# A last expert with its own order, x turned inside the branches, and four transfers moved from ScalarE to SyncE

### What does this kernel compute?

```python
def hier_moe(h, ...):            # combine: weight of each token for each expert, 2 of 16 nonzero
    for e in range(N_EXPERTS):   # 16 experts, D_EXPERT = 512
        a = jax.nn.silu(t @ w_gate[e]) * (t @ w_up[e])
        y = y + combine[:, e:e + 1] * (a @ w_down[e])

def first_block(x, ...):
    x = mixer_sublayer(x, ...)
    x = x + hier_moe(rmsnorm(x, ln2_g), ...)
    return rmsnorm(x, final_g)

def hybrid_layer(x, tbl, ...):
    x = x + 0.5 * swiglu(rms_norm(x, ffn1_norm), ffn1_w_in, ffn1_w_out)
    h = rms_norm(x, mix_norm)
    proj = h @ w_mix_in
    o_a = banded_attention(q_a, k_a, v_a, tbl[:, :8], 128, sinks_a)     # bias by distance
    kv_c = compress_kv(..., cmp_pos, cmp_w1, cmp_b1, cmp_w2, cmp_b2)    # the compressed path
    o_cmp, o_sel = nsa_cmp_sel(q_b, k_c, v_c, k_s, v_s, tbl_b)
    o_win = banded_attention(q_b, k_w, v_w, tbl_b, 512, None)
    x = x + mix @ w_mix_out
    x = x + 0.5 * swiglu(rms_norm(x, ffn2_norm), ffn2_w_in, ffn2_w_out)
```

### What was edited?

The last expert leaves the loop early on all three engines and has an order of its own: ScalarE does its Silu and `a_few` ahead of the second half of the expert before, VectorE its gated product and `aT_few_lo` around the halves of that expert, and TensorE goes between the two experts' halves. `turn_sums`, inside both branches, turns each half of x as soon as `down_added` says that it is summed; `x_half` goes and `x_final` counts for both. The two transfers for the compressed path and the two for the bias tables are issued by SyncE behind the loads of the first feed-forward and ahead of those of the mixing input.

```diff
--- before.py
+++ after.py
@@ -480,6 +480,13 @@
                 load(u + 4, w2_[c0:c0 + 256, :].rearrange("(k p) n -> p k n", p=P), k=2)
 
             ffn(U_FFN1, "ffn1_w_in_2", "ffn1_w_out_2")
+            sp.wait_ge(tok_ready, 8)
+            sp.dma_start(cmp_w1, a["cmp_w1_2"][0].rearrange("k (pp q) h -> q k pp h", q=P)).then_inc(cmp_in, 16)
+            sp.dma_start(cmp_w2, a["cmp_w2_2"][0].rearrange("k q d -> q k d")).then_inc(cmp_in, 16)
+            sp.wait_ge(bias_stored, 32)
+            for n in range(2):
+                sp.dma_start(bias_t[:, n], bass.AP(bias_rows, n * HEADS * REL_W, [[1, P], [REL_W, HEADS], [1, S]])).then_inc(bias_in, 16)
+
             def mix_load(u):
                 g, kh = MIX_ORDER[(u - U_MIX) // 2], (u - U_MIX) % 2
                 load(u, unit_src(a["w_mix_in_2"][0], 512 * kh, 512 * g))
@@ -779,6 +786,9 @@
                     pickT_out(e)
                     if e:
                         y_out(e - 1, 0)
+                    if e == N_EXP - 1:
+                        break
+                    if e:
                         split_hi(s + 7)
                     silu_few(e)
                     if e:
@@ -788,6 +798,11 @@
                     if e:
                         split_hi(s + 8)
                     a_few(e)
+                silu_few(N_EXP - 1)
+                split_hi(U_FFN1 - 1)
+                a_few(N_EXP - 1)
+                y_out(N_EXP - 2, 1)
+                split_hi(U_FFN1)
                 y_out(N_EXP - 1, 0)
                 y_out(N_EXP - 1, 1)
 
@@ -804,11 +819,6 @@
             rms(2)
             split_hi(U_FFN1 + 3)
             rms(3)
-            act.dma_start(cmp_w1, a["cmp_w1_2"][0].rearrange("k (pp q) h -> q k pp h", q=P)).then_inc(cmp_in, 16)
-            act.dma_start(cmp_w2, a["cmp_w2_2"][0].rearrange("k q d -> q k d")).then_inc(cmp_in, 16)
-            act.wait_ge(bias_stored, 32)
-            for n in range(2):
-                act.dma_start(bias_t[:, n], bass.AP(bias_rows, n * HEADS * REL_W, [[1, P], [REL_W, HEADS], [1, S]])).then_inc(bias_in, 16)
 
             def ffn(u0, c0, posts):
                 u = chunks(u0, c0, FFN_FULL, posts)
@@ -1401,15 +1413,22 @@
                     aT_few_lo(e)
                     if e == 0:
                         pick_of(8, N_EXP)
+                gated_few(N_EXP - 1)
+                y_out_lo(N_EXP - 2, 0)
+                aT_few_lo(N_EXP - 1)
+                y_out_lo(N_EXP - 2, 1)
+                slot_w_out(N_EXP - 1)
+                split_lo(U_FFN1 - 1)
                 y_out_lo(N_EXP - 1, 0)
+                split_lo(U_FFN1)
                 y_out_lo(N_EXP - 1, 1)
                 dve.tensor_copy(sc[:, 10:12], sc[:, 0:2]).then_inc(down_added, 4 * N_EXP)
                 for half in range(2):
                     cs = slice(512 * half, 512 * half + 512)
                     dve.wait_ge(y_used, 2 * (N_EXP - 1) + half + 1)
                     dve.tensor_tensor(x[:, :, cs], ps[:, 4 + 2 * half:6 + 2 * half, :], x[:, :, cs], ALU.add).then_inc(down_added, 2)
-                    dve.wait_ge(down_added, adds + 2 * half + 2)
-                    x_half()
+                dve.wait_ge(down_added, adds + 4)
+                x_final()
 
             def all_experts():
 
@@ -2163,17 +2182,27 @@
                     fold_rows(up_rows, 4 * SLOTS)
                     if e:
                         down_few(e - 1, 1)
+                    if e == N_EXP - 1:
+                        break
+                    if e:
                         pe.wait_ge(y_half_lo, 2 * e - 1)
                     if e < N_EXP - 4:
                         pe.wait_ge(gath_set, KT + 2 * e + 1)
                         gather(KT + 2 * e + 1)
                     if e:
                         scatter(e - 1, 0)
+                scatter(N_EXP - 2, 0)
+                down_few(N_EXP - 1, 0)
                 scatter(N_EXP - 2, 1)
-                down_few(N_EXP - 1, 0)
                 down_few(N_EXP - 1, 1)
                 scatter(N_EXP - 1, 0)
                 scatter(N_EXP - 1, 1)
+
+            def turn_sums():
+
+                for half in range(2):
+                    pe.wait_ge(down_added, adds + 2 * half + 2)
+                    transpose_cols(x, ident, (2 * half, 2 * half + 1), ENTRY_BANKS)
 
             adds = 4 + 4 * (N_EXP - 1)
             count()
@@ -2181,13 +2210,12 @@
             is_few = pe.value_load(few_i[0:1, 0:1], min_val=0, max_val=1)
             with pe.If(is_few > 0):
                 few_experts()
+                turn_sums()
             with pe.Else():
                 pe.wait_ge(h2_lo_set, 2)
                 u = chunks(U_MOE, 0, N_EXP, 4)
                 last_down(u, N_EXP - 1, adds)
-            for half in range(2):
-                pe.wait_ge(tok_ready, 7 + half)
-                transpose_cols(x, ident, (2 * half, 2 * half + 1), ENTRY_BANKS)
+                turn_sums()
 
             def narrow(u, banks):
 
```

### What did one profiled run look like?

The page is one execution under the profiler, slowest core; times in us unless marked ns, Lnnn a source line. Parts: engine busy times, 40 slices in busy tenths (PEclk is TensorE's granted clock), DMA queues, the critical chain, the costliest instruction groups (busy, mean ns, idle before and its releaser), DMA issues.

```text
span 1107.5 us, 13659 instructions
## 1 busy us (share of the span) xinstructions
PE 1033.0 (93%) x5255; PEld 861.3 (78%) x5255; DVE 732.7 (66%) x802; ACT 611.5 (55%) x695; POOL 52.3 (5%) x46
## 2 busy tenths in 40 slices
PE   4999999997899999999779999999988798999998
PEld 3788788777778787777568888888877686888887
DVE  4523784677899999999655555567284655556655
ACT  5386433437898989988544443436352435444341
POOL 0011451010000000000000000000000000000000
PEclk8999999996999999999899999999887899999999
DMA  8833344362899999999687555545220124655521
GB/s 283 286 111 118 115 153 141 109 213 87 317 375 371 359 377 376 375 375 387 248 263 232 190 187 178 204 153 182 85 76 1 38 79 149 191 189 189 189 76 38
DMA packets 117023, 223.32 MB, mean 202 GB/s; under 512 B 6426, under 2 KB 12713, under 8 KB 116970
## 3 DMA queue, kind: packets, MB, share of 16 engines
q1 hardware_dynamic: 112862, 216.77, 56.7%
q10 hardware_dynamic: 3724, 4.57, 1.4%
q0 software_dynamic: 384, 1.24, 0.3%
HBM read 221.49 MB, written 1.07 MB: 201 GB/s over the span
## 4 chain that ended last, share of the span: by engine, by line
PE 78%; DVE 11%; ACT 5%; issue 3%; ACTq 1%; DMA 0%; DVEq 0%
PE ps L1802 17%; PE ps L1804 17%; PE ps L1803 17%; PE ps L2077 6%; PE ps L2078 6%; DVE w_lo L947 5%; ACT w_hi L526 4%; PE ps L2118 2%; PE ps L2319 1%; PE ps L2088 1%; PE ps L1948 1%; PE ps L2101 1%; DVE y_lo L1378 1%; PE ps L2032 1%; PE ps L2282 1%
## 5 line engine op out<-in xcount | busy, mean ns | idle before, releaser
L947 DVE TENSOR_TENSOR w_lo<-w_raw,w_hi 128x2048 fp32r<-128x2048 f32 x204 | 466.3, 2289 | 162.7 <-ACT w_hi L526 161.0
L526 ACT ACTIVATE w_hi<-w_raw 128x2048 fp32r<-128x2048 f32 x204 | 390.1, 1915 | 197.3 <-PE ps L1804 193.4
L1802 PE MATMUL ps<-w_hi,h_hi 128*128 128x512 f32 (+1 forms) x720 | 281.3, 391 | 12.1 <-DVE h_lo L974 7.2
L1803 PE MATMUL ps<-w_lo,h_hi 128*128 128x512 f32 (+1 forms) x720 | 276.1, 384 | 0.0
L1804 PE MATMUL ps<-w_hi,h_lo 128*128 128x512 f32 (+1 forms) x720 | 276.0, 383 | 0.0
L1802 PEld LDWEIGHTS ps<-w_hi,h_hi 128*128 128x128 f32 x720 | 137.3, 191 | 41.5 <-issue 6.3
L1804 PEld LDWEIGHTS ps<-w_hi,h_lo 128*128 128x128 f32 x720 | 136.9, 190 | 26.8
L1803 PEld LDWEIGHTS ps<-w_lo,h_hi 128*128 128x128 f32 x720 | 137.3, 191 | 24.7
L1802 PE MATMUL ps<-w_hi,aT_hi 128*128 128x512 f32 x176 | 68.9, 391 | 0.0
L1804 PE MATMUL ps<-w_hi,aT_lo 128*128 128x512 f32 x176 | 68.5, 389 | 0.0
L1803 PE MATMUL ps<-w_lo,aT_hi 128*128 128x512 f32 x176 | 68.5, 389 | 0.0
(11 more groups left out here) (338 smaller groups left out, 1298.9 us busy)
## 6 DMA issues: line engine op xcount, KB each, us to landing
w_raw<-in_ffn_w_in SPq DMA_DIRECT2D x44, 1024.0 KB, 5.1
w_raw<-in_w_exp_gate SPq DMA_DIRECT2D x32, 1024.0 KB, 7.3
w_raw<-in_w_exp_up SPq DMA_DIRECT2D x32, 1024.0 KB, 7.0
w_raw<-in_w_exp_down SPq DMA_DIRECT2D x32, 1024.0 KB, 7.4
w_raw<-in_w_in SPq DMA_DIRECT2D x22, 1024.0 KB, 5.5
w_raw<-in_ffn_w_out SPq DMA_DIRECT2D x22, 1024.0 KB, 5.0
w_raw<-in_w_mix_in SPq DMA_DIRECT2D x8, 1024.0 KB, 5.3
w_raw<-in_w_out SPq DMA_DIRECT2D x4, 1024.0 KB, 5.3
```

The lines of the kernel that those rows point to most:

```text
L526: act.activation(w_hi[:, u % SPLIT, :], w_raw[:, u % RAW, :], ACT.Copy).then_inc(hi_ready, 1)
L947: dve.tensor_tensor(w_lo[:, u % SPLIT, :], w_raw[:, u % RAW, :], w_hi[:, u % SPLIT, :], ALU.subtract).then_inc(lo_ready, 1)
L1802: pe.matmul(out, hi, w_h, start=first, stop=False)
L1803: pe.matmul(out, hi, w_l, start=False, stop=False)
```

### How fast was the old version?

| | us |
|---|---|
| three runs | 1100.66, 1102.92, 1107.02 |
| profiled execution: time, span | 1109.5, 1107.5 |
| TensorE matmul busy over the span | 1033.0 (93%) |
| VectorE busy | 732.7 (66%) |
| ScalarE busy | 611.5 (55%) |
| TensorE busy of 26.0 us at 500 to 526 (experts), granted clock | 25.48, 1.00 |
| TensorE busy of 23.0 us at 526 to 549 (last expert), granted clock | 16.03, 0.85 |
| TensorE busy of 18.0 us at 564 to 582 (first chunk of the feed-forward), granted clock | 11.69, 0.86 |
| TensorE busy of 28.0 us at 582 to 610 | 28.00 |
| SyncE issues the last three loads of the first feed-forward | 688.72 to 699.46 |
| SyncE issues the first load of the mixing input | 704.53 |
| queue of ScalarE, all its transfers | 4.57 MB |

### What was expected?

The prediction took TensorE to bound the kernel nearly everywhere, so its idle at the two places was the whole gain: 1102.9 - 7 - 5.5 = 1090.4 us, given as 1090.5, range 1085 to 1096.5.

### What happened to the run time?

The edit saved 1.1% of the run time.

| | before | after |
|---|---|---|
| median (runs), us | 1104.97 (1100.66 to 1113.03, 4 runs) | 1095.22 (1092.6 to 1097.09, 4 runs) |
| profiled execution: span, mean granted clock | 1107.5, 0.961 | 1092.0, 0.975 |

The ratio is 0.9887, 95% interval 0.9841 to 0.9932: about 12.5 us faster by the ratio; the two medians are 9.75 us apart.

What follows compares the result with a forecast made beforehand.

Steps and rivals of the forecast that it cites:

- The transfers: First feed-forward chunk: without ScalarE's issuing, TensorE's 6.3 us wait loses 4.9 us, full-clock transposes 0.6 more: 5.5 us.
- The seam from the last expert to the feed-forward: Last expert to first feed-forward: its start moves from 551.97 to about 545, 7 us, about 2 hanging on the clock.
- The part on the last expert: Last expert's down matmuls: with its activations put first, they start at about 533 instead of 537.34.
- The wait of about 1 us: Last expert's seam: the second half waits about 1 us for its own weight split.
- the turning of x no longer passes the end of the branch: Ahead of the first feed-forward: x turned inside the branches, where TensorE had waited 2.52 us for x.
- SyncE, forecast harmless: Mixing-input loads: transfers take SyncE 8.8 us, later loads shift some 12, off the path; otherwise 1103 us in all.

### Why was the prediction right, and where it was not?

The forecast was 1090.5 us in 1085 to 1096.5, from 1102.9 and so faster by 12.5 us; measured were 1095.22 us, 4.7 above the forecast and inside the range, and a ratio of 0.9887, again 12.5 us. The direction and both places were right; that the gain fits to the tenth is luck, as the last points show. The main cause of the gain is that ScalarE no longer issues the four transfers ahead of the first Silu: with that alone the kernel took 1098.72 us against 1109.69 (ratio 0.991, 0.9876 to 0.9944), and TensorE's wait in the feed-forward's first chunk went from 6.31 to 1.56 us. The second is the last expert's order: alone 1101.58 us, ratio 0.9946 (0.9912 to 0.9981). These two ratios add up to more than the whole change gave; part of each is clock and not work, as said at the end. The turning inside the branches alone changed nothing (0.9996, 0.9955 to 1.0036).

- **The transfers, forecast 5.5 us.** ScalarE's Silu stood behind the issuing of them, and TensorE behind the Silu. Right in mechanism and size: with the transfers alone the first chunk fell from 30.45 to 24.60 us, 5.85 less, of which the wait is 4.75 and the transposes behind it, now at full clock, 0.77 (forecast 4.9 and 0.6). In the whole change it fell only to 27.17, 3.28 less, since its first matmuls ran at half clock. With x turned after the branch instead, the turns had the half clock and the chunk took 24.78 us.
- **The seam from the last expert to the feed-forward, forecast 7 us.** It gave 5.69, from 23.70 to 18.01. The part on the last expert held: its down matmuls start 4.66 us after the last fold (531.86 less 527.20; forecast about 4.7) and at full clock. The wait of about 1 us that the forecast had for the second half's weight split did not come, as the other expert's scatter stands between the two halves.
- **The step that failed** is "the turning of x no longer passes the end of the branch", which was to take away the 2.52 us of idle ahead of the turns. True of the turning; but the feed-forward behind it passes the end of the branch in its place, and TensorE idles 3.26 us there with no releaser. So with the new order and the transfers moved, the new place gains 2.60 us before the feed-forward (18.01 against 20.61 with x turned outside), the first chunk after the idle starts at half clock and loses 2.39, and 0.2 us are left.
- **Why leaving the branch costs 2.2 to 5 us.** TensorE waits for a block of code. In all eight kernels traced a packet of code comes at the end of the branch and TensorE goes on 1.4 to 1.6 us after it has landed. With few weights in flight the packet starts as the last matmul ends, and the idle is 2.24 to 2.54 us. Two kernels that left the branch with the weights streaming got it 2.2 and 2.5 us later and idled 4.77 and 5.03 us. With the loads held back, the code block was the only packet in its 2 us and the idle fell from 5.03 to 2.52 us, in the kernel with order and transfers and x turned outside. The cost moved rather than went, since TensorE then stood 2.01 us one matmul into the feed-forward: the next packet of code came 3.7 us after TensorE had gone on, behind the weights now let go, and 0.7 us after it without the hold. By the Trainium skill, "Runtime: NRT & Kernel Launch", section "Instruction fetch mechanics", such a fetch stops the engine at a taken branch, and the trace agrees: the code packet comes ahead of each restart. That it waits behind the weights is what the held loads show.
- **SyncE, forecast harmless.** Right: issuing took it 10.65 us, not 8.8, the first load behind the transfers was issued 5.9 us later, not some 12, and the stretch from the last feed-forward loads to the first `w_mix_out` load stayed at 70.0 us.
- **The total fits better than its terms, by luck.** Forecast 7 + 5.5 = 12.5; the two places gave 5.69 + 3.28 = 8.97 us in the profiled executions. The rest of the 15.5 us between them lies mostly in the attention, whose code is the same: 149.28 us at granted clock 0.87 before, 144.43 at 0.89 after. The forecast had no term for that. Nor is it shown to be the change's: with the turning alone, which gained nothing, the attention took 143.38 us.

How much of the measured 12.5 us is such clock was not settled. Of 25 later runs of the kernel before, 9 took 1100.46 to 1105.25 us at a mean granted clock of 0.969 to 0.974, and 16 took 1108.98 to 1115.09 at 0.959 to 0.966. With the turning alone 5 of 10 were above 1108. With the order alone or the transfers alone none of 20 was above 1106.4, and none of four of the whole change above 1097.1. The fastest runs, 1100.46 and 1092.6, are 7.9 us apart, near the 8.97 of the two places. Against 1103.30 us, the median of the nine, the transfers alone were 4.6 us faster, the order alone 1.7 and the whole change 8.1; over the two places together their traces gave 6.4, 2.0 and 9.0. From these figures my estimate is that 8 to 9 us are what the change does at its two places, and that the rest of the 12.5 is the lower clock in 16 of the 25 runs. Why some kernels meet the lower clock in the attention more often than others was not tried.

### What carries over to other kernels?

An engine that computes on the critical path should not issue transfers that nobody needs yet: 8.8 us of issuing on ScalarE cost 5.5 us of TensorE, and on SyncE's queue, ahead of loads that run far in advance, nothing. Work moved across the end of a branch does not take the branch's cost with it; look at what now stands directly behind it, and at the clock of the matmuls after the idle. And before a sum is called right, compare the stretches that the change touches with those that it does not.

### What was not expected of the hardware?

- Leaving a branch stopped TensorE for 2.24 to 2.93 us with few or no weights in flight, 3.26 us in the whole change, and 4.77 and 5.03 us with the queues full; one packet of code (0.02 MB) came ahead of the restart, and ended 1.4 to 1.6 us before it in all eight traces.
- After an idle of 3.26 us the feed-forward's first matmuls ran at 1.2 GHz, 0.63 us each in place of 0.39. The chunk took 27.17 us, and 24.78 where 3.3 us of turns, at half clock themselves, came between the idle and its start.
- The same code in the attention took 143.0 to 149.3 us by the clock it was granted, 0.90 to 0.87, in executions of kernels that differ only before it.
